# Macaron decoder layer on eight cores: pooling split into a VectorE part and a TensorE part, conv evacuation shared between ScalarE and VectorE

## The chip, the cores and the metric

One Trainium2 chip, all 8 cores. Each core runs the same program on its own 4096 tokens (half a sequence of the batch of 4); there is no exchange between cores. The metric is the device time in microseconds of the slowest core, as the median of the runs.

## The reference, cut to what matters

```python
x = x + 0.5 * swiglu1(rmsnorm(x))
h = rmsnorm(x)
a, g, p = split(h @ w_in)                 # 512 columns each
u = a * sigmoid(g)
u = causal_depthwise_conv(u, conv_dw, conv_dw_b)          # width 31
u = silu(layernorm(u, conv_ln_g, conv_ln_b))
conv_out = u @ conv_pw
for gi, w in enumerate((2, 4, 8, 16)):    # 4 groups of 128 channels
    mixed[gi] = trailing_mean(p[gi], w) - p[gi]
pool_out = concat(mixed[gi] @ pool_w[gi]) * pool_scale
x = x + concat(conv_out, pool_out) @ w_out
x = x + 0.5 * swiglu2(rmsnorm(x))
y = rmsnorm(x)
```

Model width 1024, feed-forward width 2816, sequence 8192, batch 4, float32 in and out. The kernel multiplies in bfloat16 and adds up in float32.

## The kernel before, in words

The activations lie transposed: channels on the 128 partitions, tokens along the free dimension. A core takes its 4096 tokens in 4 tiles of 1024, each as two halves of 512 tokens, A and B. For each tile it runs first the feed-forward part `ffn1`, then the `mixer`, then `ffn2`. In the first tile 32 tokens of history go along as a third, small piece. This document is about the mixer, which runs four times; they are called mixer 0 to mixer 3 here.

Every operation is put on its engine's list in the order in which the Python code calls `S.op`, and each engine works its list strictly in that order. Waits come from the buffers that an operation reads and writes. So the order of the calls in `mixer` (L522 to L545) sets the order of the work on each engine. That order before is: the depthwise convolution of A, four chunks of 128 channels (`conv_chunk`, L552); the first chunk of B; `evacstats(A)`; B's second chunk; `ln_apply(A)`; B's last two chunks; `pw_stage(A)`; `evacstats(B)`; `pool_stage(A)`; `ln_apply(B)`; `wout_stage(A)`; `pw_stage(B)`; `pool_stage(B)`; the norm statistics of A for `ffn2`; `wout_stage(B)`.

- `conv_chunk` does the convolution on TensorE, as 31 matmuls with diagonal matrices (L576). The diagonals are built in groups of 8, 8, 8 and 7 (L566), by VectorE (tile `dgr`) for chunks 0 and 1 and by GpSimd (tile `dgp`) for chunks 2 and 3. Each has a ring of 3 groups, so the fourth group of a chunk is built when the first has been used.
- `evacstats` brings a chunk from its PSUM bank to `convo` in float32 (L588), from there to a bfloat16 copy (L593) and a bfloat16 square (L599), all three on ScalarE. TensorE sums copies and squares over channels with matmuls against a matrix of ones (L595, L601). `bfr` is a ring of 4.
- `ln_apply` makes mean and inverse deviation (L608 to L626, with ScalarE's Ln and Exp at L618 and L620 between), and scales `convo` in two VectorE steps per chunk (L631, L634); ScalarE writes `yb` (L637).
- `pw_stage` is the pointwise product: 16 matmuls into 4 banks, brought to `catT` by ScalarE (L648).
- `pool_stage` builds the trailing sums of group g by g+1 additions on VectorE (L659, 10 in all for the 4 groups), makes `mixed` (L666), multiplies it (one matmul per group, L678) and brings the result to `catT` (L679). `mixed` is a ring of 2 (`NMX`, L202). For the core's very first half tile two tiny operations per group (L671, L674) mend the first 16 tokens.
- `wout_stage` is the output projection: 8 chunks of 8 matmuls, each reading all of `catT`, and each added to `xT` by VectorE straight from its bank (L691).

The 8 PSUM banks are handed out in a ring (`bank`, L241) that skips banks which are held. A bank is written again once its readers are done. The weights come by DMA through a ring of 6 slots (`wr`), issued from GpSimd's queue.

## Time and profile before

| | us |
|---|---|
| median of the 2 runs | 2833.45 (2831.04 to 2835.85) |
| the profiled execution | 2831.99 |
| its span on the slowest core (core 3) | 2830.3 |
| spans of the 8 cores | 2818.9 to 2830.3 |
| TensorE, share of the span busy | 2571.6 (91%) |
| VectorE | 927.3 (33%) |
| ScalarE | 659.5 (23%) |
| GpSimd | 294.1 (10%) |
| TensorE's mean granted clock, all cores | 0.956 to 0.961 |

The span runs from the first to the last instruction on one core. A granted clock of 1.00 is the 2.4 GHz level and 0.50 the 1.2 GHz level. PE is TensorE, DVE is VectorE, ACT is ScalarE and POOL is GpSimd. An instruction's duration is longer than its distance to the next one of the same kind, since they overlap: the distance between starts is what a queue of them costs.

### The profile page before, as it was taken

What the parts mean: (1) busy time and instruction counts of PE and PEld (TensorE: products, weight loads), DVE (VectorE), ACT (ScalarE), POOL (GpSimd) and SP (SyncE); (2) the same over time, 40 slices, a digit from 0 to 9 for tenths busy, and PEclk for the clock granted to TensorE, in tenths of its full rate; (3) what the DMA queues carried; (4) which work ended last, traced back from release to release, by engine and by line L of the source; (5) the groups of instructions that cost most, each with busy time, mean ns of one, the idle gap of its engine ahead of it and who ended that gap; (6) DMA issues with size and microseconds to landing.
All of it is one profiled execution on the core that took longest, in us unless ns stands there. A gap on an engine that the chain in (4) does not pass through costs nothing.

```text
span 2830.3 us, 34332 instructions; the slowest of 8 cores (2818.9 to 2830.3 us)
## 1 busy us (share of the span) xinstructions
PE 2571.6 (91%) x11840; PEld 1115.4 (39%) x11840; DVE 927.3 (33%) x1310; ACT 659.5 (23%) x1057; POOL 294.1 (10%) x272
## 2 busy tenths in 40 slices
PE   3999997999799998799979999889997999988998
PEld 1444432444244433244424443234443444333443
DVE  2222356222322235522232224442223222364223
ACT  2102324201220132420132113332113112243112
POOL 0000040000000014000000001300000000310000
PEclk9999997999899999799989999989998999989999
DMA  8254232374646441336573544033546545303552
GB/s 145 42 83 71 40 45 30 49 97 61 131 92 86 67 59 26 45 49 82 71 171 61 83 66 69 1 52 59 86 87 135 82 71 81 45 1 53 81 71 73
DMA packets 191123, 198.07 MB, mean 70 GB/s; under 512 B 8432, under 2 KB 174576, under 8 KB 190960
## 3 DMA queue, kind: packets, MB, share of 16 engines
q0 software_dynamic: 170944, 162.02, 40.8%
q1 hardware_dynamic: 20016, 33.86, 4.2%
q8 instruction: 105, 1.72, 0.2%
q14 instruction: 58, 0.48, 0.1%
HBM read 341.08 MB, written 16.78 MB: 126 GB/s over the span
## 4 chain that ended last, share of the span: by engine, by line
PE 81%; DVE 6%; DMA 5%; ACT 4%; issue 3%; SPq 1%; DVEq 0%; ACTq 0%
PE bank L340 72%; PE bank L576 7%; DMA xT_sb<-xT 4%; PE bank L351 3%; DVE psc L659 1%; DMA outT<-xT_sb 1%; DVE hT_sb L373 1%; ACT bfr L349 1%; DVE dgr L566 1%; SPq L723 1%; DVE xT_sb L707 1%; DVE mixed L666 1%; DVE tmpf L631 1%; ACT L356 0%; ACT bfr L593 0%
## 5 line engine op out<-in xcount | busy, mean ns | idle before, releaser
L340 PE MATMUL bank<-hT_sb,wr 128*128 128x512 bf16 (+1 forms) x6848 | 1410.6, 368 | 13.4 <-DVE hT_sb L373 7.4
L340 PEld LDWEIGHTS bank<-hT_sb,wr 128*128 128x128 bf16 x6848 | 640.5, 98 | 776.8 <-issue 32.2
L340 PE MATMUL bank<-actT_sb,wr 128*128 128x512 bf16 (+1 forms) x2992 | 622.3, 369 | 0.0
L396 DVE TENSOR_TENSOR actT_sb<-bank,tmpf 128x512 bf16<-128x512 f32 (+1 forms) x374 | 246.1, 661 | 923.2 <-PE bank L340 894.8
L394 ACT ACTIVATE tmpf<-bank 128x512 f32<-128x512 f32 (+1 forms) x374 | 214.4, 574 | 1268.4 <-PE bank L340 1261.5
L340 PEld LDWEIGHTS bank<-actT_sb,wr 128*128 128x128 bf16 x2992 | 281.3, 98 | 334.7 <-issue 7.7
L409 DVE SCALAR_TENSOR_TENSOR xT_sb<-bank,xT_sb 128x512 f32<-128x512 f32 (+1 forms) x272 | 176.8, 660 | 363.7 <-PE bank L340 361.2
L351 PE MATMUL bank<-bfr,ones_sb 128*128 128x512 bf16 (+1 forms) x272 | 117.3, 431 | 137.4 <-ACT bfr L349 103.9
L349 ACT ACTIVATE bfr<-xT_sb 128x512 bf16<-128x512 f32 (+1 forms) x272 | 150.2, 599 | 313.2 <-PE bank L351 147.2
L373 DVE SCALAR_TENSOR_TENSOR hT_sb<-xT_sb,vecs_sb,stt 128x512 bf16<-128x512 f32 (+1 forms) x208 | 132.1, 707 | 253.5 <-ACT stt L359 253.5
L307 POOL DMA_DIRECT2D wr<-ffn_w_down x64 | 52.4, 819 | 938.9 <-PE bank L340 938.9
L576 PE MATMUL bank<-ubuf,dgr 128*128 128x512 bf16 x496 | 125.0, 398 | 16.4 <-DVE dgr L566 9.8
L566 POOL TENSOR_TENSOR dgp<-ident_sb,wh_sb 128x1024 bf16<-128x1024 bf16 x64 | 125.2, 1979 | 137.3 <-PE bank L576 136.0
L566 DVE TENSOR_TENSOR dgr<-ident_sb,wh_sb 128x1024 bf16<-128x1024 bf16 x64 | 95.4, 1511 | 123.4 <-PE bank L576 123.4
L340 PE MATMUL bank<-catT,wr 128*128 128x512 bf16 x512 | 127.8, 416 | 3.7 <-ACT catT L679 3.7
L307 POOL DMA_DIRECT2D wr<-ffn_w_gate x48 | 43.0, 895 | 835.9 <-PE bank L340 742.3
L576 PE MATMUL bank<-ubuf,dgp 128*128 128x512 bf16 x496 | 116.3, 378 | 7.2
L351 PEld LDWEIGHTS bank<-bfr,ones_sb 128*128 128x128 bf16 x272 | 26.8, 99 | 228.3 <-issue 226.7
L340 PEld LDWEIGHTS bank<-catT,wr 128*128 128x128 bf16 x512 | 53.7, 105 | 77.4 <-issue 28.0
L576 PEld LDWEIGHTS bank<-ubuf,dgr 128*128 128x128 bf16 x496 | 46.7, 100 | 92.0 <-issue 49.2
L576 PEld LDWEIGHTS bank<-ubuf,dgp 128*128 128x128 bf16 x496 | 44.8, 96 | 77.4 <-issue 29.5
L707 DVE SCALAR_TENSOR_TENSOR xT_sb<-xT_sb,vecs_sb,stt 128x512 f32<-128x512 f32 x64 | 43.1, 745 | 42.5 <-ACT stt L359 42.5
(59 smaller groups left out, 715.7 us busy)
## 6 DMA issues: line engine op xcount, KB each, us to landing
wr<-ffn_w_gate POOLq DMA_DIRECT2D x32, 1024.0 KB, 12.7
wr<-ffn_w_up POOLq DMA_DIRECT2D x32, 1024.0 KB, 16.4
wr<-ffn_w_down POOLq DMA_DIRECT2D x32, 1024.0 KB, 11.0
xT_sb<-xT SPq DMA_DIRECT2D x64, 256.0 KB, 9.2
outT<-xT_sb SPq DMA_DIRECT2D x64, 256.0 KB, 3.9
wr<-ffn_w_gate POOLq DMA_DIRECT2D x16, 768.0 KB, 10.2
wr<-ffn_w_up POOLq DMA_DIRECT2D x16, 768.0 KB, 13.4
wr<-ffn_w_down POOLq DMA_DIRECT2D x32, 384.0 KB, 11.2
```

The costliest lines, as they stand in the source:

```text
L307: S.dma("pool", lambda e, dst=dst, src=src: e.dma_start(out=dst, in_=src), writes=[wring_b[slot]], group="w")
L340: ins = t.matmul(ps_ap, lhsT=l, rhs=r, start=(i == 0), stop=(i == n - 1))
L349: S.op("act", lambda a, i=i, c=c: a.activation(out=bfr[i][:, 0:n], in_=xT[:, c, sub.sl], func=AF.Square), reads=[sbufs.x[c]], writes=[bfr_ ...
L351: S.op("pe", lambda t, i=i, c=c: t.matmul(bk[:, 0:n], lhsT=ones[:], rhs=bfr[i][:, 0:n], start=(c == 0), stop=(c == KC - 1)), reads=[bfr_b[ ...
L373: S.op("dve", lambda v, c=c: v.scalar_tensor_tensor(out=hT[:, c, sub.sl], in0=xT[:, c, sub.sl], scalar=vecs[:, vcol + c:vcol + c + 1], in1 ...
L394: S.op("act", lambda a: a.activation(out=tmpf[ti][:, 0:n], in_=bg[:, 0:n], func=AF.Silu), reads=[bg_b], writes=[tmpf_b[ti]])
L396: S.op("dve", lambda v: v.tensor_tensor(out=actT[:, fl, sub.sl], in0=bu[:, 0:n], in1=tmpf[ti][:, 0:n], op=ALU.mult), reads=[bu_b, tmpf_b[t ...
L409: S.op("dve", lambda v: v.scalar_tensor_tensor(out=xT[:, dc, sub.sl], in0=bk[:, 0:n], scalar=0.5, in1=xT[:, dc, sub.sl], op0=ALU.mult, op1 ...
L566: S.op("pool" if on_pool else "dve", lambda v, dt_=dt_, nj=nj, wsl=wsl: v.tensor_tensor(out=dt_[:, 0:nj, :], in0=ident[:].unsqueeze(1).to_ ...
L576: ins = t.matmul(bk[:, 0:n], lhsT=dt_[:, jj, :], rhs=ubuf[ui][:, c, 2 + j:2 + j + n], start=(j == 0), stop=(j == CONV_W - 1))
L631: S.op("dve", lambda v, c=c, ti=ti: v.tensor_tensor(out=tmpf[ti][:, 0:n], in0=convo[:, c, 0:n], in1=lnV[:, 0:n], op=ALU.mult), reads=[conv ...
L707: S.op("dve", lambda v, c=c: v.scalar_tensor_tensor(out=xT[:, c, sub.sl], in0=xT[:, c, sub.sl], scalar=vecs[:, V_FIN + c:V_FIN + c + 1], i ...
```

## The change

Four things. `pool_stage` becomes `pool_dve` (additions and `mixed`) and `pool_pe` (matmul and evacuation); `pool_dve` is called directly after `ln_apply` of the same half, and takes the groups in the order 3, 2, 1, 0. `mixed` has four buffers. `evacstats` becomes `evac_part`: ScalarE makes copy and square straight from the bank, and VectorE writes `convo` from the bank, after both of them. The matmuls of the statistics come after every second chunk.

```diff
-    NMX = 2
+    NMX = 4
...
         conv_chunk(B_, 0)
-        evacstats(A_)
+        evac_part(A_)
         conv_chunk(B_, 1)
         ln_apply(A_)
+        pool_dve(A_, first_of_core)
         conv_chunk(B_, 2)
         conv_chunk(B_, 3)
         pw_stage(A_, wpw, wpw_b)
-        evacstats(B_)
-        pool_stage(A_, wpl, wpl_b, first_of_core)
+        evac_part(B_)
+        pool_pe(A_, wpl, wpl_b)
         ln_apply(B_)
+        pool_dve(B_, False)
         wout_stage(A_, wos)
         p2 = hook(A_.sub, A_.sbufs)
         while deferred:
             hist_copy(deferred.pop(0))
         pw_stage(B_, wpw, wpw_b)
-        pool_stage(B_, wpl, wpl_b, False)
+        pool_pe(B_, wpl, wpl_b)
...
-    def evacstats(st):
+    def evac_part(st):
         n = st.n
-        s1, s1_b = bank(hold=True)
-        s2, s2_b = bank(hold=True)
-        st.s1, st.s1_b, st.s2, st.s2_b = s1, s1_b, s2, s2_b
+        st.s1, st.s1_b = bank(hold=True)
+        st.s2, st.s2_b = bank(hold=True)
+        st.bfi = []
         for c in range(CC):
             bk, bk_b = st.cbanks[c]
-            S.op("act", lambda a, bk=bk, c=c: a.activation(out=convo[:, c, 0:n], in_=bk[:, 0:n], func=AF.Identity,
-                                                           bias=vecs[:, V_CB + c:V_CB + c + 1]),
-                 reads=[bk_b, vecs_b], writes=[convo_b[c]])
+            bcol = vecs[:, V_CB + c:V_CB + c + 1]
+            i1 = nxt("bfr", NBF)
+            S.op("act", lambda a, bk=bk, i1=i1, bcol=bcol: a.activation(out=bfr[i1][:, 0:n], in_=bk[:, 0:n],
+                                                                        func=AF.Identity, bias=bcol),
+                 reads=[bk_b, vecs_b], writes=[bfr_b[i1]])
+            i2 = nxt("bfr", NBF)
+            S.op("act", lambda a, bk=bk, i2=i2, bcol=bcol: a.activation(out=bfr[i2][:, 0:n], in_=bk[:, 0:n],
+                                                                        func=AF.Square, bias=bcol),
+                 reads=[bk_b, vecs_b], writes=[bfr_b[i2]])
+            S.op("dve", lambda v, bk=bk, c=c, bcol=bcol: v.tensor_scalar(out=convo[:, c, 0:n], in0=bk[:, 0:n],
+                                                                         scalar1=bcol, scalar2=None, op0=ALU.add),
+                 reads=[bk_b, vecs_b, bfr_b[i1], bfr_b[i2]], writes=[convo_b[c]])
             release(bk_b)
...
+            st.bfi.append((i1, i2))
+            if len(st.bfi) == 2 or c == CC - 1:
+                stats_pe(st)
...
-    def pool_stage(st, wpl, wpl_b, fixup):
+    def pool_dve(st, fixup):
...
-        for g in range(CC):
+        for g in (3, 2, 1, 0):
...
+            st.mix.append((g, mi))
+
+    def pool_pe(st, wpl, wpl_b):
+        n = st.n
+        for (g, mi) in st.mix:
             bk, bk_b = bank()
             mm_group(bk[:, 0:n], [(wpl[:, g, 0:128], mixed[mi][:, 0:n])], [wpl_b, mixed_b[mi]], bk_b)
```

`stats_pe` holds the two matmuls per chunk against `ones` that stood in `evacstats`. TensorE's own order stays as it was, but for the order of the four pooling groups; so does GpSimd's.

On VectorE, at the place where B's second conv chunk gets its diagonals (mixer 1), there stands before, from the last diagonals of B's first chunk to the layer norm of A:

```order
L566 TENSOR_TENSOR dgr0<-ident_sb,wh_sb 128x896
L566 TENSOR_TENSOR dgr1<-ident_sb,wh_sb 128x1024
L566 TENSOR_TENSOR dgr2<-ident_sb,wh_sb 128x1024
L566 TENSOR_TENSOR dgr0<-ident_sb,wh_sb 128x1024
L566 TENSOR_TENSOR dgr1<-ident_sb,wh_sb 128x896
L608 TENSOR_SCALAR lnM<-bank3 128x512
```

And at the same place with the change:

```order
L569 TENSOR_TENSOR dgr0<-ident_sb,wh_sb 128x896
L600 TENSOR_SCALAR convo<-bank6,vecs_sb 128x512
L600 TENSOR_SCALAR convo<-bank7,vecs_sb 128x512
L600 TENSOR_SCALAR convo<-bank0,vecs_sb 128x512
L600 TENSOR_SCALAR convo<-bank1,vecs_sb 128x512
L569 TENSOR_TENSOR dgr1<-ident_sb,wh_sb 128x1024
L569 TENSOR_TENSOR dgr2<-ident_sb,wh_sb 128x1024
L569 TENSOR_TENSOR dgr0<-ident_sb,wh_sb 128x1024
L569 TENSOR_TENSOR dgr1<-ident_sb,wh_sb 128x896
L625 TENSOR_SCALAR lnM<-bank3 128x512
```

Four evacuations of A, the last of which waits for ScalarE's last square of A, now stand ahead of the diagonals of B's second chunk.

On VectorE, at the end of B's layer norm, before (`bank6` is the first of the eight banks of A's output projection):

```order
L631 TENSOR_TENSOR tmpf0<-convo,lnV 128x512
L634 TENSOR_TENSOR tmpf0<-tmpf0,lnM 128x512
L691 TENSOR_TENSOR xT_sb<-bank6,xT_sb 128x512
L691 TENSOR_TENSOR xT_sb<-bank7,xT_sb 128x512
L691 TENSOR_TENSOR xT_sb<-bank0,xT_sb 128x512
```

And with the change:

```order
L651 TENSOR_TENSOR tmpf0<-tmpf0,lnM 128x512
L677 TENSOR_TENSOR psc0<-pbuf1 128x527
L677 TENSOR_TENSOR psc1<-psc0 128x526
...
L677 TENSOR_TENSOR psc1<-pbuf1 128x527
L684 SCALAR_TENSOR_TENSOR mixed3<-psc1,pbuf1 128x512
L714 TENSOR_TENSOR xT_sb<-bank6,xT_sb 128x512
L714 TENSOR_TENSOR xT_sb<-bank7,xT_sb 128x512
L714 TENSOR_TENSOR xT_sb<-bank0,xT_sb 128x512
```

All 14 pooling instructions of B now stand between B's layer norm and the first evacuation of A's output projection. On TensorE the projection's first bank and the pointwise product of B, which follows the projection, share `bank6`, before and with the change; with the change:

```order
L340 MATMUL bank6<-catT,wr1 128x512 [waits d_pool_w_1,s_act,s_dve]
L340 MATMUL bank6<-catT,wr1 128x512 x7
...
L340 MATMUL bank5<-catT,wr2 128x512 x7
L340 MATMUL bank6<-yb,wr5 128x512 [waits s_act,s_pe,s_dve]
L340 MATMUL bank6<-yb,wr5 128x512 x3
```

Nothing moved here: the point is the wait on VectorE (`s_dve`) in the row before the last.

## Rows read from the trace of the kernel before

**Rows 1.** The page: shares of the chain that ended last, by engine.

```profile
PE 81%; DVE 6%; DMA 5%; ACT 4%; issue 3%; SPq 1%; DVEq 0%; ACTq 0%
```

**Rows 2.** Busy time by stretch: length, PE, PEld, DVE, ACT, POOL, PEclk, DMA.

```profile
1748.00:1874.00 126.00, 99.02 (x382) 36.47 (x381) 67.76 (x73) 43.49 (x66) 35.56 (x21) 0.86 0.24 35
1818.00:1837.40 19.40, 9.58 (x29) 2.86 (x30) 10.05 (x16) 11.93 (x20) 0.78 (x1) 0.71 0.00 0
1854.00:1873.50 19.50, 9.84 (x30) 2.73 (x29) 10.15 (x15) 9.29 (x16) 1.81 (x2) 0.66 0.58 85
```

**Rows 3.** Timeline of PE in mixer 2: start, length, line, operation, count.

```profile
1790.83 0.38 PE L595 MATMUL bank<-bfr,ones_sb 128*128 128x512 bf16 x1
...
1794.79 7.79 PE L576 MATMUL bank<-ubuf,dgr 128*128 128x512 bf16 x31
...
1818.02 3.61 PE L340 MATMUL bank<-yb,wr 128*128 128x512 bf16 x16 [0.17 <-ACT yb L637]
...
1835.83 0.58 PE L340 MATMUL bank<-mixed,wr 128*128 128x512 bf16 x1 [3.32 <-DVE mixed L666]
1837.34 16.81 PE L340 MATMUL bank<-catT,wr 128*128 128x512 bf16 x64 [0.93 <-ACT catT L679]
1853.98 3.62 PE L340 MATMUL bank<-yb,wr 128*128 128x512 bf16 x16
...
1865.84 0.59 PE L340 MATMUL bank<-mixed,wr 128*128 128x512 bf16 x1 [3.32 <-DVE mixed L666]
...
1873.50 15.83 PE L340 MATMUL bank<-catT,wr 128*128 128x512 bf16 x64
```

**Rows 4.** Timeline of ACT in mixer 2.

```profile
1791.31 0.63 ACT L593 ACTIVATE bfr<-convo 128x512 bf16<-128x512 f32 x1 [14.80 <-PE bank L595]
...
1822.23 0.68 ACT L588 ACTIVATE convo<-bank,vecs_sb 128x512 f32<-128x512 f32 x1
...
1831.07 1.27 ACT L679 ACTIVATE catT<-bank,vecs_sb 128x512 bf16<-128x512 f32 x2 [1.36 <-PE bank L340]
...
1858.19 0.68 ACT L679 ACTIVATE catT<-bank,vecs_sb 128x512 bf16<-128x512 f32 x1
...
1867.11 4.38 ACT L349 ACTIVATE bfr<-xT_sb 128x512 bf16<-128x512 f32 x8
```

**Rows 5.** Timeline of DVE in mixer 2.

```profile
1791.10 1.22 DVE L566 TENSOR_TENSOR dgr<-ident_sb,wh_sb 128x1024 bf16<-128x1024 bf16 x1 [0.60 <-PE bank L576]
1796.79 1.09 DVE L566 TENSOR_TENSOR dgr<-ident_sb,wh_sb 128x896 bf16<-128x896 bf16 x1 [4.47 <-PE bank L576]
1797.80 0.68 DVE L608 TENSOR_SCALAR lnM<-bank 128x512 f32<-128x512 f32 x1
...
1805.00 2.17 DVE L631 TENSOR_TENSOR tmpf<-convo,lnV 128x512 f32<-128x512 f32 x1
...
1816.89 0.70 DVE L659 TENSOR_TENSOR psc<-pbuf 128x527 f32<-128x527 f32 x1
...
1835.60 0.68 DVE L608 TENSOR_SCALAR lnM<-bank 128x512 f32<-128x512 f32 x1
...
1846.99 3.07 DVE L691 TENSOR_TENSOR xT_sb<-bank,xT_sb 128x512 f32<-128x512 f32 x5
...
1854.86 0.70 DVE L659 TENSOR_TENSOR psc<-pbuf 128x527 f32<-128x527 f32 x1
...
1864.90 0.69 DVE L666 SCALAR_TENSOR_TENSOR mixed<-psc,pbuf 128x512 bf16<-128x512 f32 x1 [0.17 <-DVE psc L659]
```

**Rows 6.** Timeline of POOL in mixer 2.

```profile
1804.46 11.16 POOL L566 TENSOR_TENSOR dgp<-ident_sb,wh_sb 128x896 bf16<-128x896 bf16 x5 [19.03 <-PE bank L576]
```

**Rows 7.** B's second conv chunk in mixer 1, timeline of PE.

```profile
1102.15 9.33 PE L576 MATMUL bank<-ubuf,dgr 128*128 128x512 bf16 x31
```

**Rows 8.** Busy time by stretch of 2 us, as rows 2: where the clock falls and rises.

```profile
1826.00:1828.00 2.00, 1.09 (x3) 0.21 (x2) 0.00 (x0) 1.85 (x4) 0.00 (x0) 0.51 0.00 0
1842.00:1844.00 2.00, 2.00 (x8) 0.82 (x7) 1.79 (x4) 1.04 (x1) 0.00 (x0) 0.72 0.00 0
```

More of the change, by code:

```diff
@@ L550, in __init__ @@
             self.cbanks = [None] * CC
+            self.done_c = 0
     def conv_chunk(st, c):
@@ L579, in conv_chunk, with stats_pe @@
             S.op("pe", fn, reads=[dt_b, ubuf_b[ui][c], uhist_b[ui]], writes=[bk_b])
-    def evacstats(st):
+    def evac_part(st):
         n = st.n
-        s1, s1_b = bank(hold=True)
-        s2, s2_b = bank(hold=True)
-        st.s1, st.s1_b, st.s2, st.s2_b = s1, s1_b, s2, s2_b
+        st.s1, st.s1_b = bank(hold=True)
+        st.s2, st.s2_b = bank(hold=True)
+        st.bfi = []
         for c in range(CC):
             bk, bk_b = st.cbanks[c]
-            S.op("act", lambda a, bk=bk, c=c: a.activation(out=convo[:, c, 0:n], in_=bk[:, 0:n], func=AF.Identity,
-                                                           bias=vecs[:, V_CB + c:V_CB + c + 1]),
-                 reads=[bk_b, vecs_b], writes=[convo_b[c]])
-            release(bk_b)
-            i1 = nxt("bfr", NBF)
-            S.op("act", lambda a, i1=i1, c=c: a.activation(out=bfr[i1][:, 0:n], in_=convo[:, c, 0:n], func=AF.Copy),
-                 reads=[convo_b[c]], writes=[bfr_b[i1]])
+            bcol = vecs[:, V_CB + c:V_CB + c + 1]
[10 more added lines that the diff above has]
+                 reads=[bk_b, vecs_b, bfr_b[i1], bfr_b[i2]], writes=[convo_b[c]])
+            release(bk_b)
+            st.bfi.append((i1, i2))
+            if len(st.bfi) == 2 or c == CC - 1:
+                stats_pe(st)
+    def stats_pe(st):
+        n = st.n
+        s1, s1_b, s2, s2_b = st.s1, st.s1_b, st.s2, st.s2_b
+        while st.bfi:
+            c = st.done_c
+            i1, i2 = st.bfi.pop(0)
             S.op("pe", lambda t, i1=i1, c=c: t.matmul(s1[:, 0:n], lhsT=ones[:], rhs=bfr[i1][:, 0:n],
@@ L597, in evacstats @@
                  reads=[bfr_b[i1], ones_b], writes=[s1_b])
-            i2 = nxt("bfr", NBF)
-            S.op("act", lambda a, i2=i2, c=c: a.activation(out=bfr[i2][:, 0:n], in_=convo[:, c, 0:n], func=AF.Square),
-                 reads=[convo_b[c]], writes=[bfr_b[i2]])
             S.op("pe", lambda t, i2=i2, c=c: t.matmul(s2[:, 0:n], lhsT=ones[:], rhs=bfr[i2][:, 0:n],
@@ L603, in evacstats @@
                  reads=[bfr_b[i2], ones_b], writes=[s2_b])
+            st.done_c += 1
     def ln_apply(st):
@@ L649, in pw_stage @@
                  reads=[bk_b], writes=[catT_b[co]])
-    def pool_stage(st, wpl, wpl_b, fixup):
+    def pool_dve(st, fixup):
         n, ui = st.n, st.ui
         L = 16 + n
-        for g in range(CC):
+        st.mix = []
+        for g in (3, 2, 1, 0):
             src, src_b = pbuf[ui][:, g, :], [pbuf_b[ui][g], phist_b[ui]]
@@ L676, in pool_stage @@
                      reads=[fix_b, pbuf_b[ui][g]], writes=[mixed_b[mi]])
+            st.mix.append((g, mi))
+    def pool_pe(st, wpl, wpl_b):
+        n = st.n
+        for (g, mi) in st.mix:
             bk, bk_b = bank()
```

## The prediction

> **What bounds the kernel now.** I read the page first. The chain that ended last is TensorE for 81% [rows 1]: over the whole kernel TensorE is the bound, and the change takes nothing from it, since its matmuls are the same in number and in order. What can be won are TensorE's holes. So the second view was busy time by stretch, over one mixer. Mixer 2 has 126 us with 99.0 of PE busy, at a mean clock of 0.86 [rows 2]. Nearly all of the hole lies in two stretches: 19.4 us with 9.6 busy between A's pointwise product and A's output projection, and 19.5 us with 9.8 busy between that projection and B's, both at a low clock (0.71 and 0.66). Third, the timelines of the single engines in these stretches. In the first, ScalarE works almost without a pause (11.9 of 19.4) at three steps per chunk, and then pooling waits for VectorE; in the second, the pooling chain of VectorE starts only at 1854.86, when the last output chunk has been added, and its last `mixed` comes at 1864.90 [rows 5], with TensorE behind it at 1865.84 [rows 3]. All four mixers have this shape; I work out mixer 2 and multiply.
>
> **The change part by part.** Times are those of mixer 2 before; each step gives the time with the change.
>
> *Statistics of A and the second conv chunk of B.* TensorE comes to the statistics at 1790.83 as before [rows 3]. ScalarE, which had to wait for the ring `bfr`, goes on at 1791.31 [rows 4]. From there it now has four ACTIVATEs on banks. Two of that kind (L679) take 1.27 [rows 4], so they start 0.59 apart and one takes 0.68: the last ends at 1791.31 + 3 x 0.59 + 0.68 = 1793.76. The last statistics matmul can then end near 1794.2, some 0.7 us earlier than before. But this gain doesn't arrive: on VectorE the four `convo` evacuations now stand ahead of the diagonals of B's second chunk, and the fourth waits for that last square. It starts at 1793.85, the next instruction 0.60 later (five L691 from banks take 3.07 [rows 5]: (3.07 - 0.68)/4 = 0.60), the first group of diagonals takes 1.22 [rows 5], and TensorE goes on at 1793.85 + 0.60 + 1.22 + 0.08 = 1795.75. Before, these diagonals were long there, and it went on at 1794.79 [rows 3]. Price: +0.96 us.
>
> *Layer norm of A.* It follows the chunk's fourth group of diagonals (1796.79, then L608 at 1797.80 [rows 5]). That group needs both the three groups before it on VectorE (three times some 1.13 from 1794.45, so 1797.85) and TensorE's first eight matmuls; so L608 moves by 1.06. Beside GpSimd's builds a VectorE step of the norm takes 2.17 instead of 0.68 [rows 5], as long as one build (five in 11.16, or 2.2 each [rows 6]). GpSimd moves by the same 1 us and has five builds still, so five steps are slow, as before. The pointwise product of A starts at 1818.02 + 1.05 = 1819.07. The Trainium skill ("SBUF — State Buffer", Who interferes with whom) says that whichever of the two engines starts first holds the shared port for its whole instruction; by that rule, too, five builds can hold up five steps only, and the pooling of A, which now comes behind the norm, meets none.
>
> *Statistics of B, pooling of A.* ScalarE starts on B at 1822.23 + 1.05 = 1823.28 [rows 4] and has eight ACTIVATEs 0.59 apart instead of twelve: the last ends at 1828.1. VectorE starts the pooling of A at 1816.89 + 1.05 = 1817.94 [rows 5]. Its 14 instructions take what those of B take before: from 1854.86 to 1864.90 and 0.61 more [rows 5], 10.65 us. So it ends at 1828.6; then the four evacuations of B (4 x 0.60) to 1831.0. The bank ring gives the first pooling matmul the bank of B's first conv chunk, so it waits for the first evacuation, 1829.3, and the last for the second. Before, from the last pooling matmul to the projection passed 1837.34 - 1835.83 = 1.51 us [rows 3]. With the last at about 1830.4 the projection starts near 1832, some 5.3 us earlier than before.
>
> *Where this gain goes.* The projection of A takes 1853.98 - 1837.34 = 16.6 us [rows 3], so TensorE is through at 1848.6. The pointwise product of B needs the projection's first bank, thus L691 of chunk 0, and ahead of that VectorE now has: the norm of B from 1831.0, which takes 1846.99 - 1835.60 = 11.39 us [rows 5], to 1842.4; the pooling of B, 10.65, to 1853.05; L691 itself, 0.69, and 0.06 for the signal. The product starts at 1853.8, against 1853.98. The wait on ScalarE is gone, and one on VectorE for a bank has taken its place: 5.2 us of idle TensorE. Behind the waiting matmul stand all the rest of the mixer. So up to here the change is worth -0.2 us.
>
> *The second stretch.* From here on the pooling of B is done already. Before, the last pooling matmul started 11.86 us after the product (1853.98 to 1865.84 [rows 3]), ScalarE's squares for the next norm 1.27 after that, at +13.13 [rows 4], and the projection of B at +19.5. With the change the 16 matmuls stand 0.215 us apart at full clock, (3.61 - 0.38) / 15 [rows 3], 3.5 in all, or twice that, and ScalarE's four pooling evacuations end the stretch: squares at +6.55 at full clock (the first L679 came 4.21 after the product, at 1858.19 [rows 4]; 4.21 + 3 x 0.59 + 0.59) or at +9.5 (6.9 + 4 x 0.43 + 0.9) at half. That is a gain of 6.6 or 3.6 us. The clock falls some 4 us after dense work ends (busy to 1821.5, 0.51 from 1826) and comes back after more than 5 us of dense work (started 1837.34, 0.72 in 1842 to 1844) [rows 3, 8]. After 5.2 us of waiting I expect it low, and back only near the end of this stretch: I take 4.5. The Trainium skill ("TensorE: Matmul & The Clock Gate", HAM oscillation — how this bites in real kernels) speaks against the change here: a kernel that idles between bursts starts each burst at half clock. By that rule alone the gain is the 3.6, and the sum would be 3.6 us worse over four mixers.
>
> *Small terms.* The first mixer has 8 instructions of 16 columns to mend the first tokens, now on the path: at most 8 x 0.60, and being so narrow I take +2 us, once. The hole before B's second conv chunk grows from little to about 1.9 us; in mixer 1 the clock fell there already and the 31 matmuls took 9.33 instead of 7.79 [rows 3, 7]. I count 1.5 us for the two mixers that don't show it, at even odds: +1.5 in all. GpSimd's weight DMAs wait for the product and the pooling of B and move with them by a few us; the projection of B and the first half of the next up-projection lie before their use and hide that: nothing.
>
> Sum: 4 x (-0.2 - 4.5) + 2 + 1.5 = -15.3 us. Against the profiled execution's 2831.99 this gives 2816.7; the median shown stands 1.5 above that execution, so 2818.
>
> **Rivals.**
>
> *The clock holds (faster).* If the wait before B's product doesn't bring the clock down, or it is back at once, the second stretch gains 6.6 and the projection of B runs in 64 x 0.215 = 13.8 instead of 15.8, 2.0 more: 4 x (-0.2 - 6.6 - 2.0) + 2 = -33 us, 2800. For it: in the second stretch before, the clock fell only after a hole had opened. Against: 5.2 us without a matmul is longer than any hole that left it whole in this mixer.
>
> *The wait for the bank isn't the last (faster).* If VectorE's chain is 5 us shorter than I add up, the product of B starts right after A's projection, without a clock fall: 5.2 more than the first rival, 4 x -14.0 + 2 = -54, 2779. Against: each link is a measured one and none is optional.
>
> *The new holes cost more than pooling gives (slower).* The one before B's second conv chunk: if the clock falls there in every mixer and stays down for 20 matmuls, at 0.21 each that is 4.2 us per mixer, handed through the diagonals, the norm of A and VectorE's chain to B's product. Two mixers have paid 1.5 of it. Then 4 x (4.2 - 0.2 - 3.6) - 3 + 2 = about 0, and the colder projection of B behind (1 us each) gives +4: 2838. It decides from 3.6 us per mixer on. For it: with 8 matmuls in 5 us it is the emptiest stretch ahead of dense work. Against: before, the low clock lasted for 8 matmuls there, and some 13 in A's projection.
>
> **How the numbers follow.** My forecast, the bank wait with a half-clock product, has 0.67: 2818, with 2805 to 2830 as its own range. The clock holding has 0.14, the bank wait not being last 0.05, the slower one 0.14. The range from 2796 to 2838 holds the first, most of the second and most of the last. A measurement of this kernel can tell about 2%, or 57 us, from no change: under 2777 lies almost nothing, 0.04; over 2890 0.02; between, 0.94.
>
> **What would show it.** Right: no wait of TensorE on `mixed` any more, and a new wait of TensorE of about 5 us on VectorE's L714, just before B's pointwise product; a wait of 1.5 to 2 us on the diagonals ahead of B's second conv chunk; the projection of A some 5 us earlier after the conv start, that of B 4 to 5. ScalarE's busy time falls by some 20 us (32 instructions of 0.6 fewer), VectorE's rises by 22 (32 of 0.68). Wrong: pooling instructions of A at 2.2 us beside GpSimd's; a product of B that starts without a wait; or a mixer that still takes 125 us up to B's projection.

## The result, and the profile after

The change is worth little: the ratio to the kernel before is 0.9985, with a 95% interval of 0.9978 to 0.9992. Of the 2833 us before that is 4.2 us less (2.3 to 6.2). Predicted were 15.3 less. The direction is right, the size is not.

| | before | after |
|---|---|---|
| median, us | 2855.94 (34 runs, lowest 2826.21) | 2828.04 (35 runs, lowest 2821.82) |
| profiled execution | 2831.99 | 2823.67 |
| its span, slowest core | 2830.3 | 2822.1 |

In many runs of either kernel the chip granted the cores of one die, or of both, a lower clock; the ratio above and all ratios below leave such runs out on both sides, and the medians of the rest are 2830.3 (17 runs) and 2826.2 (23 runs). Busy times by engine and the shares of the chain that ended last, from the page of after:

```profile
PE 2571.4 (91%) x11840; PEld 1116.7 (40%) x11840; DVE 948.3 (34%) x1342; ACT 638.2 (23%) x1025; POOL 293.7 (10%) x272
PE 79%; DVE 8%; DMA 5%; issue 4%; ACT 3%; SPq 1%; DVEq 0%; ACTq 0%
```

VectorE rose by 21 us and ScalarE fell by 21, as predicted, and TensorE's work is the same. In the chain [rows 1] VectorE has gained two points at the cost of TensorE and ScalarE.

For this and all later kernels I read the same seven points of a mixer from the timeline of TensorE, as times after the mixer's first convolution matmul, and took the mean over 8 cores x 4 mixers (they scatter by 0.7 to 1.8 us; for e4 over cores 4 to 7 only). `stA`: A's first statistics matmul; `cB1`: B's second conv chunk; `pwA`, `outA`: pointwise product and output projection of A; `pwB`, `outB`: the same of B; `ffn`: the first up-projection that follows.

```
kernel            stA    cB1    pwA    outA   pwB    outB   ffn
before           41.60  45.59  69.72  89.22 104.98 124.49 139.71
after            41.30  46.44  70.75  87.66 108.25 122.55 138.14
e1_token         41.43  46.52  70.65  84.47 106.08 120.56 136.16
e2_evac_only     41.71  46.85  71.02  93.49 109.54 129.06 144.42
e3_pool_only     41.38  45.35  69.27  84.89 105.43 119.43 134.86
e4_token_diag    41.80  45.22  70.18  84.08 105.65 120.02 135.52
e5_poolb_first   41.41  45.39  69.50  85.11 103.29 115.75 131.24
e6_evac_first    41.76  45.76  70.09  85.71 101.03 120.41 135.66
e7_interleave    41.45  45.43  69.54  85.16 100.70 117.31 132.62
e8_first_token   41.30  46.39  70.70  84.54 107.17 119.55 135.09
e9_fill          41.55  45.54  69.80  85.42 101.06 113.45 128.79
e10_fill_early   41.48  45.47  69.45  83.83  99.13 111.93 127.19
```

The expectations below often quote single mixers instead: 46.1 and 47.3 at `cB1` are mixer 2 of before and of after.

Of the first two rows: the second conv chunk of B is 0.85 later (predicted 0.96), A's product 1.03 later (1.05). But A's projection starts only 1.6 earlier where 5.3 was predicted, and B's product 3.3 later where 0.2 earlier was predicted. The stretch from there to B's projection shrinks by 5.2, from 19.5 to 14.3 (4.5 predicted). Behind it, up to `ffn`, a mixer takes 0.4 more (15.2 and 15.6). A whole mixer is 1.6 shorter.

Now mixer 2 of after (core 5, its slowest; before it was core 3), whose convolution starts at 1743.20 (before: 1748.68), so that 5.48 has to be added to a time of after to set it against [rows 3 to 5]. TensorE:

```profile
1788.61 0.38 PE L617 MATMUL bank<-bfr,ones_sb 128*128 128x512 bf16 x1 [0.20 <-PE bank L614]
1790.49 9.43 PE L579 MATMUL bank<-ubuf,dgr 128*128 128x512 bf16 x31 [1.51 <-DVE dgr L569]
...
1815.36 3.61 PE L340 MATMUL bank<-yb,wr 128*128 128x512 bf16 x16 [0.18 <-ACT yb L654]
...
1826.57 0.59 PE L614 MATMUL bank<-bfr,ones_sb 128*128 128x512 bf16 x1 [3.96 <-ACT bfr L593]
...
1828.68 1.91 PE L340 MATMUL bank<-mixed,wr 128*128 128x512 bf16 x4
1832.09 15.30 PE L340 MATMUL bank<-catT,wr 128*128 128x512 bf16 x64 [1.49 <-ACT catT L702]
1852.87 6.47 PE L340 MATMUL bank<-yb,wr 128*128 128x512 bf16 x16 [5.49 <-DVE xT_sb L714]
1859.18 1.03 PE L340 MATMUL bank<-mixed,wr 128*128 128x512 bf16 x4
1863.12 3.94 PE L351 MATMUL bank<-bfr,ones_sb 128*128 128x512 bf16 x7 [2.91 <-ACT bfr L349]
```

The holes stand in the brackets: 1.51 on the diagonals; 3.96 in the middle of B's statistics, on ScalarE's copy; 1.49 on `catT`; 5.49 on the bank, before B's product; 2.91 on the first square for the next norm. The one on the diagonals and the one on the bank were predicted, the 3.96 was not. The four pooling matmuls stand in a row in both places: no wait on `mixed` is left. ScalarE at the second hole:

```profile
1819.57 0.68 ACT L593 ACTIVATE bfr<-bank,vecs_sb 128x512 bf16<-128x512 f32 x1
1820.14 0.69 ACT L597 ACTIVATE bfr<-bank,vecs_sb 128x512 bf16<-128x512 f32 x1
1820.71 0.70 ACT L593 ACTIVATE bfr<-bank,vecs_sb 128x512 bf16<-128x512 f32 x1
1821.28 0.71 ACT L597 ACTIVATE bfr<-bank,vecs_sb 128x512 bf16<-128x512 f32 x1
1825.63 0.69 ACT L593 ACTIVATE bfr<-bank,vecs_sb 128x512 bf16<-128x512 f32 x1 [3.64 <-DVE convo L600]
...
1831.86 1.28 ACT L635 ACT_TABLE_LOAD   x1
```

ScalarE makes the copies and squares of two chunks 0.57 apart and then stands still for 3.64 us, released by VectorE's `convo` evacuation. VectorE there:

```profile
1795.13 0.68 DVE L625 TENSOR_SCALAR lnM<-bank 128x512 f32<-128x512 f32 x1
...
1802.34 2.17 DVE L648 TENSOR_TENSOR tmpf<-convo,lnV 128x512 f32<-128x512 f32 x1
...
1814.23 0.70 DVE L677 TENSOR_TENSOR psc<-pbuf 128x527 f32<-128x527 f32 x1
...
1824.73 1.40 DVE L600 TENSOR_SCALAR convo<-bank,vecs_sb 128x512 f32<-128x512 f32 x2
1827.00 0.75 DVE L600 TENSOR_SCALAR convo<-bank,vecs_sb 128x512 f32<-128x512 f32 x1 [0.86 <-ACT bfr L597]
1828.16 0.75 DVE L600 TENSOR_SCALAR convo<-bank,vecs_sb 128x512 f32<-128x512 f32 x1 [0.41 <-ACT bfr L597]
1828.83 0.68 DVE L625 TENSOR_SCALAR lnM<-bank 128x512 f32<-128x512 f32 x1
...
1841.25 0.70 DVE L677 TENSOR_TENSOR psc<-pbuf 128x527 f32<-128x527 f32 x1
1852.04 4.87 DVE L714 TENSOR_TENSOR xT_sb<-bank,xT_sb 128x512 f32<-128x512 f32 x8
```

VectorE pools A until 1824.73 and only then takes the first `convo` of B. That instruction lists the two `bfr` buffers among what it reads. It doesn't read their data; the entry is there so that it comes after ScalarE's square. But a buffer that has a reader outstanding may not be written, and `bfr` is a ring of 4: the copy of the third chunk needs the buffer of the first. So ScalarE waits for VectorE, and VectorE afterwards for ScalarE (0.86 and 0.41). From the groups of waits:

```profile
ACT bfr L593 <- DVE convo L600: 15.3, 4, 4.4
PE bank L340 <- DVE xT_sb L714: 21.9, 4, 6.8
PE bank L579 <- DVE dgr L569: 15.8, 8, 2.5
```

The wait on `bfr` is 15.3 us in 4 times, one per mixer. This form of the evacuation is what the diff shows; I had read the entry and not followed it to the ring.

### The profile page after: what moved, and what is told of

It reads as the page before. It is cut to its first block, busy times and chain, and to the rows that moved or that the text cites. A ratio compares the mean times of both kernels' runs of the same rounds, so it can differ in the third digit from the quotient of the medians.

```text
span 2822.1 us, 34428 instructions; the slowest of 8 cores (2799.3 to 2822.1 us)
## 1 busy us (share of the span) xinstructions
PE 2571.4 (91%) x11840; PEld 1116.7 (40%) x11840; DVE 948.3 (34%) x1342; ACT 638.2 (23%) x1025; POOL 293.7 (10%) x272
## 4 chain that ended last, share of the span: by engine, by line
PE 79%; DVE 8%; DMA 5%; issue 4%; ACT 3%; SPq 1%; DVEq 0%; ACTq 0%
PE bank L340 71%; PE bank L579 5%; DMA xT_sb<-xT 4%; PE bank L351 3%; DVE psc L677 2%; DVE tmpf L648 1%; DVE dgr L569 1%; DMA outT<-xT_sb 1%; DVE hT_sb L373 1%; DVE tmpf L651 1%; ACT bfr L349 1%; DVE mixed L684 1%; DVE xT_sb L730 1%; SPq L746 0%; ACT L356 0%
## 5 line engine op out<-in xcount | busy, mean ns | idle before, releaser
L579 PEld LDWEIGHTS bank<-ubuf,dgr 128*128 128x128 bf16 x496 | 47.3, 102 | 102.3 <-issue 62.0
L593 ACT ACTIVATE bfr<-bank,vecs_sb 128x512 bf16<-128x512 f32 x32 | 22.0, 688 | 172.5 <-PE bank L614 87.9
## 6 DMA issues: line engine op xcount, KB each, us to landing
wr<-ffn_w_gate POOLq DMA_DIRECT2D x32, 1024.0 KB, 12.1
wr<-ffn_w_up POOLq DMA_DIRECT2D x16, 768.0 KB, 12.5
```

Source lines behind the costliest of these rows:

```text
L579: ins = t.matmul(bk[:, 0:n], lhsT=dt_[:, jj, :], rhs=ubuf[ui][:, c, 2 + j:2 + j + n], start=(j == 0), stop=(j == CONV_W - 1))
```

## The experiments

Three theories stood after this. **F (the false reader):** what is missing is the `bfr` wait; without it the change gives what I had summed up. **G (the chain):** the gain ends at the bank wait before B's product whatever ScalarE does; without the entry A's projection comes earlier, but B's product and the time stay. **H (the evacuation):** the relief of ScalarE is worth something by itself and carries the gain. e1 parts F from G, e2 and e3 test H, and e4 asks what the later diagonals cost. e5 to e10 ask how to be rid of the bank wait before B's product. They follow **theory C:** from A's norm to the first evacuation of A's projection the list of VectorE is the path, so work put where VectorE stands still costs nothing there.

A ratio times the 2833 us of before gives the microseconds quoted with it.

**e1: the change without the false reader.** The order against ScalarE's square is kept by a token of its own.

```diff
-                 reads=[bk_b, vecs_b], writes=[bfr_b[i2]])
+                 reads=[bk_b, vecs_b], writes=[bfr_b[i2], evac_o[c]])
...
-                 reads=[bk_b, vecs_b, bfr_b[i1], bfr_b[i2]], writes=[convo_b[c]])
+                 reads=[bk_b, vecs_b, evac_o[c]], writes=[convo_b[c]])
```

> The change, but the VectorE evacuation of a conv chunk no longer counts as a reader of the bfr buffers; it waits for ScalarE through a mark of its own, so bank accesses stay in the same order. Theory F (in the changed kernel ScalarE's third chunk of B waits 3.6 us for a VectorE evacuation that stands behind the pooling of A, only because bfr is on its list of reads): the wait ACT L593 on DVE L600 is gone, stats and pooling of B's half end earlier, from A's pointwise product to A's output projection falls from 16.7 us to about 13, VectorE's chain loses 2 to 2.7 us, so 2 to 2.7 us per mixer less than the change: 0.995 of before (about -15 us). Theory G (the gain ends at the bank wait before B's pointwise product whatever ScalarE does, since VectorE's chain of norm, pooling and evacuation decides): the projection of A starts 4 us earlier, but B's product starts as in the change within 0.5 us, and the time stays at 0.9985 of before.

Measured: ratio 0.9948 (0.9932 to 0.9964), 14.7 us less. This interval and that of the change don't meet. ScalarE and, below, VectorE in mixer 2 (core 3):

```profile
1818.13 0.71 ACT L598 ACTIVATE bfr<-bank,vecs_sb 128x512 bf16<-128x512 f32 x1
1818.70 0.72 ACT L594 ACTIVATE bfr<-bank,vecs_sb 128x512 bf16<-128x512 f32 x1
...
1820.41 0.74 ACT L598 ACTIVATE bfr<-bank,vecs_sb 128x512 bf16<-128x512 f32 x1
```

```profile
1821.59 2.72 DVE L601 TENSOR_SCALAR convo<-bank,vecs_sb 128x512 f32<-128x512 f32 x4
1824.22 0.68 DVE L626 TENSOR_SCALAR lnM<-bank 128x512 f32<-128x512 f32 x1
```

The eight ACTIVATEs run through, 0.57 apart, and the four evacuations as well. A's projection comes 3.2 us earlier than in after (84.47 to 87.66) and B's product 2.2, where G allowed 0.5. F holds. What G says of the chain holds too, for what is left: B's product still comes 1.1 later than before, behind a bank wait of 5.8 in the mean.

**e2: before, with the shared evacuation alone**, as the change has it (`evac_part` and `stats_pe` in the place of `evacstats`, pooling as before).

```diff
-        evacstats(A_)
+        evac_part(A_)
...
-        evacstats(B_)
+        evac_part(B_)
```

> The kernel before with only the new evacuation of the conv chunks (copy and square from the bank on ScalarE, convo on VectorE); pooling not split and not moved. Theory F/G: the second conv chunk of B starts 1.2 us later as in the change (47.3 instead of 46.1 us after the conv start), and VectorE has four more instructions ahead of the pooling of A, which now start only when ScalarE is done with B's chunks; A's output projection starts 2 to 4 us later than before. Slower than before by 3 to 5 us per mixer, ratio 1.004 to 1.007. Rival H (relieving ScalarE is worth something by itself, since it worked without pause there): ratio below 0.999.

Measured: ratio 1.0065 (1.0041 to 1.0089, from two runs of this kernel), some 18 us slower, as expected; a mixer is 4.7 longer. H is wrong: the relief of ScalarE is a loss by itself. VectorE is what TensorE waits for in these stretches, and it got four instructions more ahead of its pooling. Their own length (2.6 us in e1) is the smaller part. Each of them waits for ScalarE's square, and the pooling of A, which before used the time in which VectorE stood still, now queues behind them: it starts 80.7 us after the first convolution matmul instead of 68.6, and the norm of B 91.7 instead of 87.5 (means of all mixers). The false reader costs nothing here; no wait of ScalarE on `convo` shows. From the waits of TensorE:

```profile
PE bank L340 <- DVE mixed L681: 56.1, 24, 3.5
PE bank L577 <- DVE dgr L567: 15.8, 8, 2.5
```

Before, the waits on `mixed` (L666) were 40.4 us in 18 times and those on the diagonals 9.8 in 4.

**e3: before, with the pooling part alone.**

```diff
-    NMX = 2
+    NMX = 4
...
         ln_apply(A_)
+        pool_dve(A_, first_of_core)
...
-        pool_stage(A_, wpl, wpl_b, first_of_core)
+        pool_pe(A_, wpl, wpl_b)
         ln_apply(B_)
+        pool_dve(B_, False)
...
-        pool_stage(B_, wpl, wpl_b, False)
+        pool_pe(B_, wpl, wpl_b)
```

> The kernel before with only the pooling split and moved (4 mixed buffers, groups 3 to 0); conv evacuation and statistics as before, all on ScalarE. Theory F/G: no later start of B's second conv chunk (46.1), no wait of ScalarE on VectorE; A's projection starts about 4 us earlier than before, B's pointwise product about 1 us earlier, B's projection about 5 us earlier: -20 us, ratio 0.993. Rival H (the split evacuation carries the gain): ratio above 0.997.

Measured: 2814.19, ratio 0.9945 (0.9924 to 0.9965), 15.6 us less where 20 were expected: the whole gain of the change and more. A's projection and B's come 4.3 and 5.1 earlier than before, as expected; B's product, expected 1 earlier, comes 0.4 later. Against e1 it is the same within the intervals: no cost and no gain of the shared evacuation, once its false reader is gone, can be told from the ratios (the profiled mixers are 1.3 shorter here). What it gives in B's statistics (84.47 against 84.89 at `outA`) it has lost before at `cB1` (46.52 against 45.35). VectorE here (core 3, mixer 2) shows where room is left:

```profile
1808.56 0.69 DVE L610 TENSOR_SCALAR lnM<-bank 128x512 f32<-128x512 f32 x1 [2.70 <-PE bank L597]
...
1814.74 0.69 DVE L628 SCALAR_TENSOR_TENSOR lnM<-lnM,lnV 128x512 f32<-128x512 f32 x1 [3.90 <-ACT lnV L622]
```

2.70 us idle until B's statistics are there, 3.90 while ScalarE does Ln and Exp, and behind it the pooling of B and the bank wait of TensorE, 5.20 before B's product.

**e4: e1, with VectorE's evacuation of A behind the diagonals of B's second chunk.**

```diff
         conv_chunk(B_, 1)
+        evac_dve(A_)
         ln_apply(A_)
...
         evac_part(B_)
+        evac_dve(B_)
         pool_pe(A_, wpl, wpl_b)
```

`evac_dve` is the loop over VectorE's four evacuations, taken out of `evac_part`.

> As e1_token, and the four VectorE evacuations of A come after the diagonals of B's second conv chunk instead of ahead of them. Theory: the hole before that chunk goes back from 1.9 us of waiting on diagonals to what the statistics leave (chunk starts at about 45.4 us after the conv start instead of 47.3), so 1.3 to 1.9 us per mixer less than e1_token, and 0.5 to 1.5 more where the clock no longer falls there: 0.992 to 0.993 of before. If the hole didn't matter (the norm of A waits for the same evacuations anyway, now 0.6 us each later), it equals e1_token within 1 us per mixer.

Measured: ratio 0.995 (0.9934 to 0.9966), no better than e1: a miss. The hole itself is closed: B's second chunk starts 1.3 earlier (45.22 against 46.52). But A's product comes only 0.5 earlier: the norm of A stands behind the same four evacuations, wherever these are, and starts even 0.6 later than in e1. It is 1.0 shorter; on core 5 four of its steps take 2.0 to 2.4 us beside GpSimd's builds instead of five. VectorE, and below it TensorE, core 5, mixer 2:

```profile
1780.53 2.72 DVE L612 TENSOR_SCALAR convo<-bank,vecs_sb 128x512 f32<-128x512 f32 x4
...
1789.35 2.38 DVE L657 TENSOR_TENSOR tmpf<-convo,lnV 128x512 f32<-128x512 f32 x1
```

```profile
1802.48 3.61 PE L341 MATMUL bank<-yb,wr 128*128 128x512 bf16 x16 [1.89 <-ACT yb L663]
```

TensorE is at A's product earlier and waits 1.89 for `yb` there, where it waited 0.18 in after.

So the +0.96 of the forecast was a real price, but not one that a reordering alone gives back.

**e5: e3, with B's pooling ahead of B's norm on VectorE**, where it fills the 2.70.

```diff
         pool_pe(A_, wpl, wpl_b)
-        ln_apply(B_)
         pool_dve(B_, False)
+        ln_apply(B_)
         wout_stage(A_, wos)
```

> e3_pool_only (only the pooling split and moved) with B's pooling instructions on VectorE ahead of B's layer norm instead of behind it. Theory C (from A's layer norm to the first evacuation of A's projection VectorE's list is the path, and it stood still twice in e3: 2.7 us until B's statistics are summed and 3.9 us for ScalarE's Ln and Exp): the pooling fills the first hole, ScalarE is free for the second, and B's pointwise product starts 3 to 4 us earlier than in e3 (at 101 to 102 us after the conv start instead of 105.2), with a wait for the bank of 1 to 2 us instead of 5. Ratio 0.987 to 0.990. Rival (the wait before B's product isn't VectorE's chain, but a transfer or the clock): it starts at 105 as in e3, ratio 0.9945.

Measured: ratio 0.9902 (0.9876 to 0.9929), 27.8 us less, at the weak end of what was expected. B's product at 103.3 is 2.1 earlier than in e3, not 3 to 4. The wait before it is 1.2 in the mean (core 1):

```profile
1837.98 3.61 PE L340 MATMUL bank<-yb,wr 128*128 128x512 bf16 x16 [1.15 <-DVE xT_sb L699]
```

With this wait in the place of one of 5.0 in e3, the 16 matmuls take 3.6 in every mixer, at full clock, instead of 5.3 in the mean, and from there to B's projection it takes 12.5 instead of 14.0. This is one part of my first rival's clock term, nearly by itself: 1.5 us per mixer. The other part, a shorter projection of B, doesn't show (15.5 from there to `ffn`, 15.4 in e3).

The view names the bank as the end of this wait, but here it is ScalarE's last `yb`: it ends at 1837.63, VectorE's reading of the bank (L699) already at 1837.32, and so in every mixer of e5, where in e3 `yb` had been done for 10 us. VectorE takes that bank 2.8 us earlier than in e3 (101.8 against 104.6); some 0.7 of this is lost to `yb`.

A new wait shows in A's projection, after 16 of its 64 matmuls. The bank that comes next had held B's statistics, and VectorE reads these only behind the pooling (L610). In 10 of the 32 mixers TensorE waits there for more than 1.5 us, up to 4.0.

**e6: e3, with A's projection ahead of B's pooling** (the edit against e5).

```diff
-        pool_dve(B_, False)
         ln_apply(B_)
         wout_stage(A_, wos)
+        pool_dve(B_, False)
```

> e3_pool_only with the eight evacuations of A's projection on VectorE ahead of B's pooling instead of behind it. Theory C: TensorE's wait for a bank before B's pointwise product goes away altogether (product at 100.4 us after the conv start, right behind the projection), and comes back in full size behind it, since the pooling then takes 10.65 us from the last evacuation: B's projection at 119.5 to 120.5, against 119.2 in e3. Ratio 0.994 to 0.997. Rival (the bank wait and the clock that falls in it are what costs): B's projection at 114 to 115, ratio 0.988.

Measured: ratio 0.9938 (0.9914 to 0.9962, from two runs of this kernel), 17.6 us less. B's product comes at 101.0, straight behind A's projection, and the 19.4 us behind it are those of before. From the waits:

```profile
PE bank L340 <- DVE mixed L669: 26.9, 16, 2.7
```

The bank wait is gone and the wait on `mixed` is back: the rival, that the bank wait and its clock are what costs, is wrong.

**e7: e3, with one pooling group of B after every second evacuation of A's projection** (the edit against e5).

```diff
-        pool_dve(B_, False)
         ln_apply(B_)
-        wout_stage(A_, wos)
+        wout_stage(A_, wos, lambda dc: pool_dve(B_, False, (3 - dc // 2,)) if dc % 2 == 1 else None)
```

> e3_pool_only with B's pooling groups placed one by one after every second evacuation of A's projection. Theory C: VectorE has 15.5 us of work from the end of B's norm (93.8 us after the conv start) and does it in the projection's own time: B's product at 100.5, its last pooling matmul at about 109.5, B's projection at 117: 2 us per mixer less than e3, ratio 0.991 to 0.993.

Measured: 2802.03, ratio 0.9904 (0.9887 to 0.9921), 27.2 us less: a little better than expected, and no better than e5. B's product is 2.6 earlier than in e5, and its projection 1.6 later: pooling and evacuations end too late, and the four pooling matmuls wait for both (core 7: 12.1 us on L699 in 7 times, 6.4 on `mixed` in 4).

**e8: e5's order and e1's evacuation together.**

```diff
-        evacstats(B_)
+        evac_part(B_)
         pool_pe(A_, wpl, wpl_b)
-        ln_apply(B_)
         pool_dve(B_, False)
+        ln_apply(B_)
```

> e1_token (the change without the false reader) with B's pooling ahead of B's norm as in e5. Theory C (VectorE is the path, so moving the four conv evacuations per half from ScalarE to it costs there what it takes): B's product 2.4 us later than in e5 by the four instructions, and 1.2 us by the later second conv chunk: ratio 0.992 to 0.994, 0.004 above e5. Rival H (ScalarE's relief pays once the chain is shorter): at or below e5.

Measured: ratio 0.995 (0.993 to 0.9969), 0.0048 above e5 and a little worse than expected. With VectorE filled up, its four evacuations come straight onto the path: the norm of B starts 3.4 us later than in e5 (93.8 against 90.4), and B's product comes at 107.2 instead of 103.3. TensorE doesn't wait before that product, but earlier, in the middle of A's projection, for the bank of B's statistics (core 0, mixer 2):

```profile
1835.63 12.52 PE L341 MATMUL bank<-catT,wr 128*128 128x512 bf16 x47 [6.97 <-DVE lnM L626]
```

This wait is in every mixer, 3.5 to 7.0 us, 5.1 in the mean.

**e9: one group into each hole** (the edit against e7). Group 1 ahead of B's norm, group 2 inside it, while ScalarE does Ln and Exp, the others after the second and fourth evacuation of A's projection.

```diff
-        ln_apply(B_)
-        wout_stage(A_, wos, lambda dc: pool_dve(B_, False, (3 - dc // 2,)) if dc % 2 == 1 else None)
+        pool_dve(B_, False, (1,))
+        ln_apply(B_, lambda: pool_dve(B_, False, (2,)))
+        wout_stage(A_, wos, lambda dc: pool_dve(B_, False, {1: (3,), 3: (0,)}[dc]) if dc in {1: (3,), 3: (0,)} else None)
```

> The kernel before with the pooling split, and B's four pooling groups put into the places where VectorE stands still in e3: group 1 ahead of B's norm (until the statistics are summed), group 2 between the norm's L614 and L628 (while ScalarE does Ln and Exp), groups 3 and 0 after the second and the fourth evacuation of A's projection. ScalarE does the conv evacuations as before. Theory C: B's norm ends at about 94 us after the conv start as in e3, A's projection (85.1) is evacuated at once, B's product follows it without a wait at 100.7, and pooling is done by 102, so the second stretch is as short as in e5 (12.4): B's projection at 113 instead of 124.5 before: 4 x -11.4 = -45 us, ratio 0.984. If the holes can't be filled without pushing the norm (each filler delays it by its own length), B's projection comes at 115 to 116 as in e5: 0.988.

Measured: 2790.0, ratio 0.9856 (0.9841 to 0.9871), 40.8 us less, where 0.984 was expected and 0.988 if each piece delays the norm by its own length. B's product comes at 101.1 and its projection at 113.5, as expected: the waits on the bank, on `mixed` and on the bank of the statistics are gone. Core 1, mixer 2:

```profile
1813.77 15.86 PE L340 MATMUL bank<-catT,wr 128*128 128x512 bf16 x64 [1.39 <-ACT catT L689]
1829.47 3.62 PE L340 MATMUL bank<-yb,wr 128*128 128x512 bf16 x16
```

**e10: e9, and ScalarE makes copy and square of B's first chunk early, from the bank.** It does this while TensorE runs B's second chunk; `convo` is written at the old place. Group 0 changes places with group 1.

```diff
         evacstats(A_)
+        evac_early(B_, 0)
         conv_chunk(B_, 1)
...
-        pool_dve(B_, False, (1,))
+        pool_dve(B_, False, (0,))
...
-        wout_stage(A_, wos, lambda dc: pool_dve(B_, False, {1: (3,), 3: (0,)}[dc]) if dc in {1: (3,), 3: (0,)} else None)
+        wout_stage(A_, wos, lambda dc: pool_dve(B_, False, {1: (3,), 3: (1,)}[dc]) if dc in {1: (3,), 3: (1,)} else None)
```

`evac_early` holds the two ACTIVATEs; `evacstats` leaves them out for this chunk.

> As e9_fill (group 0 in the first hole, group 1 last), and ScalarE makes copy and square of B's first conv chunk from its bank ahead of A's norm, where it stands idle, instead of after A's pointwise product; convo stays with ScalarE at its old place. Theory C: from A's product to A's projection 14.4 instead of 15.6 us, since two of twelve ACTIVATEs lie earlier, and with VectorE's list no longer binding before B's product this reaches it: 1 us per mixer less than e9, ratio 0.982 to 0.983. Rival (VectorE's list still binds): same as e9 within 0.001.

Measured: 2781.07 (2776.97 to 2783.05), ratio 0.982 (0.9805 to 0.9834). It is the best version, some 51 us below the kernel before. Core 2, TensorE:

```profile
1790.79 3.61 PE L340 MATMUL bank<-yb,wr 128*128 128x512 bf16 x16 [0.17 <-ACT yb L659]
1794.24 0.38 PE L618 MATMUL bank<-bfr,ones_sb 128*128 128x512 bf16 x1
...
1805.16 16.40 PE L340 MATMUL bank<-catT,wr 128*128 128x512 bf16 x63 [1.38 <-ACT catT L706]
1821.39 3.62 PE L340 MATMUL bank<-yb,wr 128*128 128x512 bf16 x15
...
1833.53 15.89 PE L340 MATMUL bank<-catT,wr 128*128 128x512 bf16 x63
```

From A's product to its projection 14.4 us (19.3 before), no wait before B's product, and from it to B's projection 12.1 (19.5 before). The mixers of e10 are 12.5 us shorter than before, four times that is 50. Two things changed here at once. From A's product to A's projection it takes 14.4 us where e9 takes 15.6 (means), and up to there the two groups make no difference: this is the early copy and square. The exchange has no run of its own.

## Why the prediction was right in direction and wrong in size

**The step that failed** is in *Statistics of B, pooling of A*: "ScalarE starts on B at 1823.28 and has eight ACTIVATEs 0.59 apart instead of twelve: the last ends at 1828.1". They are not apart by 0.59: between the fourth and the fifth lie 4.35 us (1821.28 to 1825.63), since the fifth waits for VectorE to end the pooling of A and to take the first `convo`. The cost goes on along VectorE, which is the path. In mixer 2 the norm of B starts at 1828.83; in the frame of before that is 1834.31, against the 1831.0 of my working. Of these 3.3, 1.7 lie in the four evacuations (1.27 are the two waits for ScalarE, the rest their distance, 0.66 where I had 0.60 from L691); the other 1.6 were there when the pooling of A ended, and are the next point.

The norm then takes 12.42 instead of 11.39 (1828.83 to 1841.25): ScalarE starts its table load only at 1831.86, behind the `catT` evacuations, 0.8 after VectorE had its input ready.

Over all mixers: B's product 3.3 later than before where I had -0.2. Of these 3.5, e1 gives back 2.2 by taking this one entry away: 1.5 at the start of B's norm (82.9 us after the first convolution matmul instead of 84.4) and 0.7 in its length (11.6 instead of 12.2). With that the time is 14.7 us less (10.2 to 19.3) where my sum said 15.3, so in total the rest of the sum stands. Its parts do so only roughly, and their errors cancel in part: in e1 B's product is 1.1 later than before instead of 0.2 earlier, spread over VectorE's chain in pieces of 0.1 to 0.3, and the second stretch gains 5.0 instead of 4.5. That the time measured for the change lies inside the 2805 to 2830 of my own forecast is due to the width of that range, not to the sum.

**A second, smaller miss** is in *Layer norm of A*: "L608 moves by 1.06". In mixer 2 it moved by 2.8 (1795.13 + 5.48 against 1797.80), because the granted clock, still 0.98 in the hole before B's second chunk (1789.0 to 1790.5), was 0.52 when its matmuls began:

```profile
1790.50:1794.00 3.50, 3.50 (x8) 0.98 (x8) 2.12 (x2) 0.00 (x0) 0.00 (x0) 0.52 0.00 0
1852.87:1860.00 7.13, 7.13 (x20) 2.57 (x20) 4.04 (x7) 2.35 (x5) 0.11 (x1) 0.59 0.00 0
```

The fourth group of diagonals waits for the first eight matmuls, and these took 3.5 us. I had counted this for TensorE only, at +1.5 us in all, and not through the diagonals to VectorE. On the mean of all mixers L608 moved by 0.9 and A's product by 1.03, so in size this counts for little outside mixer 2.

**Right, by the steps:** the wait of TensorE on L714 before B's product, 5.2 predicted and 5.5 measured (21.9 in 4 times; that its size fits is luck, since both of its ends came late, the projection by 3.7 and the product by 3.5); the second stretch, 4.5 predicted and 5.2 measured; +0.96 at B's second chunk, 0.85 measured; no wait on `mixed`; ScalarE and VectorE -21 and +21 us.

In the second stretch the squares for the next norm start 9.34 after B's product (1862.21 on ScalarE), as my half-clock value of 9.5 said; from them to the projection it is 5.4 us instead of 6.4, and this last us I had not counted. The row of the product is nearly all at half clock, 6.47 for 16 matmuls; over all mixers of after it is 4.9 to 6.6, 5.7 in the mean, and the last matmuls are always at full clock again. The Trainium skill says that a kernel which idles between bursts starts each burst at half clock ("TensorE: Matmul & The Clock Gate", HAM oscillation — how this bites in real kernels). The trace agrees in the main: 29 of the 32 products of after start with matmuls 0.42 us apart, half clock; the other 3, and 13 of the 32 in e3, start at full clock and fall to half within the product. e5 is the counterpart: idle for 1.15 only, 3.61 for the same 16.

Five steps of A's norm took 2.2 to 2.4 us beside GpSimd's builds, in after as before, and the pooling instructions of A behind them 0.7 to 0.8. That is what I had drawn from five builds, and the lock rule of the Trainium skill ("SBUF — State Buffer", Who interferes with whom) agrees.

**The rivals.** That the bank wait isn't the last: wrong in after, and right in e9, which gets there by using VectorE's idle time and not by shorter work. That the clock holds: wrong in after; its price is some 1.5 us per mixer (e3 to e5) and not the 4.1 of my sum (2.1 in the stretch, 2.0 in B's projection). That the holes cost more than the pooling gives: wrong as a whole, though its mechanism took a part in mixer 2. The cause of the loss was in none of my rivals.

**Left open:** the profiled execution of the change is 8.3 us faster than that of before and the mixers add up to 6.3, while the ratio over many runs gives 4.2 (2.3 to 6.2). One profile each can't tell this apart. How the clock's price depends on the length of a wait isn't shown either: in after, a wait of 5.3 us was followed by a product of 4.9 and one of 5.4 by a product of 6.5.

## What to carry to other kernels

Where a wait is put in by naming a buffer that the instruction doesn't read, follow that buffer to its ring: it is held until that instruction is through, and whoever writes the ring next waits for it. Here one such entry cost 10 us of a gain of 15 (the two intervals allow 4 to 17), and a token of its own gave them back. When work is moved to break one wait, look for the idle time of the engine that then sets the end (VectorE's 2.7 and 3.9 us here) and cut the moved work into pieces that fit it: the same fourteen instructions gave 16 us in one block behind the norm (e3), 28 in one block ahead of it (e5), and 41 in pieces (e9). And when such a block is put ahead of something that frees a bank, look at every bank that is freed behind it, not only at the one that was waited for before: in e8 TensorE stopped in the middle of a projection.

## What the runs showed of the hardware that was not expected

- ACTIVATEs that read a bank and write `bfr` stand 0.57 us apart in a queue (128x512, after and e1), not the 0.59 that I took from two L679. Their recorded durations grow along it, from 0.68 to 0.74 in e1, while the distance stays at 0.57. So the duration of one is not what it costs, and it isn't a constant either.
- The clock's cost doesn't stay on TensorE. In after it reached VectorE's queue through the ring of diagonals: 1.75 us in mixer 2.
- VectorE's evacuations of a bank are not all alike: the TENSOR_SCALARs with `vecs` (L600, L601) took 0.73 to 0.75 each and stood 0.66 apart (four in 2.63, e1), whether they had waited or not; the additions L714 took 0.68 or so and stood 0.60 apart (eight in 4.87), and L625 0.68.
- After a wait of 3.5 to 6.8 us for a bank, the same 16 matmuls took 4.9 to 6.6 us in after; after one of at most 1.6, 3.6 in e5.
